# Modulation columns picked by matmul, a gate bias added in PSUM, and a table loaded at another time, in a six-site transformer kernel

## What was changed

Four things. (1) The modulation rows are no longer transposed and then summed: a matmul with a two-column constant (`pick`) does both, its results stay in bank 7 in places of their own, and the additions of the bias read them there. (2) The spatial gate's bias becomes a matmul of one row of ones with the bias row, which opens the accumulation; its eight loads become one, and VectorE's addition goes. (3) ScalarE's copy of the first later modulation row goes behind the query copies, and TensorE's rotation product of the queries behind the key products. (4) GpSimd loads the alibi table after another signal, and the first feed-forward site orders its first weight conversion as the other sites do.

```diff
-        bias_s = sb("b_s_rows", [P, 2, 2, P], first)
+        bsrow = sb("b_s_row", [1, 1024], first)[:, :].rearrange("p (l n) -> p l n", l=2)
...
+        pick = KB[:, C_PICK:C_PICK + 2]
...
-            for gg in range(2):
-                for L in range(2):
-                    for m in range(2):
-                        load(bias_s[gg * 64:(gg + 1) * 64, L, m, :], I["b_s"][L, 2 * m + gg].partition_broadcast(64), "base_loaded")
+            load(bsrow, I["b_s"].rearrange("l g n -> (l g n)").rearrange("(a l n) -> a l n", a=1, l=2), "base_loaded")
...
             pool.wait_ge(*at("final_scaled", 1, 1))
             load(gain_row[:, :], I["norm_gains_2"][0, 1].partition_broadcast(P), "gain_loaded")
-            pool.wait_ge(s_hl, 4)
+            pool.wait_ge(*at("attn", 1, 0, 1))
             load(alibi[:, :, :].rearrange("p h n -> p (h n)"), I["k_alibi"], "alibi_loaded")
...
-                if L == 0:
-                    ada_copy(*ADA_LATER[0])
                 act.wait_ge(*at("conv_out", L, 1))
                 act.wait_ge(*at("q_heads", L, "rope"))
                 A(csg[:, 0, 0:T], B[2][:, 0:T], ACT.Copy).then_inc(*done("q_rope_copied", L))
...
                         A(Q[NOPE:QK, h, T:TT], B[2][h * ROPE:(h + 1) * ROPE, T:TT], ACT.Copy).then_inc(*done("q_unturned_copied", L, h))
+                if L == 0:
+                    ada_copy(*ADA_LATER[0])
...
                 silu(0, f0 + 1, f0 if n else None)
-                if n:
-                    high(a + 6)
-                    hidden_high(0, f0 + 1, None)
-                else:
-                    hidden_high(0, f0 + 1, None)
-                    high(a + 6)
+                high(a + 6)
+                hidden_high(0, f0 + 1, None)
...
-            def ada_summed(L, s):
-
-                dve.wait_ge(*at("ada_T", L, s))
-                dve.reduce_sum(ada[:, L, 2 * s:2 * s + 4, :], B[7][:, :].rearrange("p (b g n) -> p b n g", b=4, g=4)[:, :, 0:2, :], AXX).then_inc(*done("ada_summed", L, s))
-
             def biased(m, b0, b1, stage):
-                TTn(ada[:, m, b0:b1, :], ada[:, m, b0:b1, :], vT[:, m, b0:b1].unsqueeze(2).to_broadcast([P, b1 - b0, 2]), ALU.add).then_inc(*done(stage, m))
+                c = 64 * m + 2 * b0
+                TTn(ada[:, m, b0:b1, :], B[7][:, c:c + 2 * (b1 - b0)].rearrange("p (b v) -> p b v", v=2), vT[:, m, b0:b1].unsqueeze(2).to_broadcast([P, b1 - b0, 2]), ALU.add).then_inc(*done(stage, m))
...
-                    dve.wait_ge(M.sem("base_loaded"), 176)
-                    by_tile = "p (t n) -> p t n"
-                    TTn(SG[:, 6 + m, 0:nq].rearrange(by_tile, n=P), B[4 + m][:, 0:nq].rearrange(by_tile, n=P), bias_s[:, L, m, :].unsqueeze(1).to_broadcast([P, nt, P]), ALU.add).then_inc(*done("sgu_branch", "biased", L, m))
-                for m in range(2):
-                    dve.wait_ge(*at("sgu_branch", "biased", L, m))
-                    TTn(SG[:, 6 + m, 0:nq], SG[:, 6 + m, 0:nq], U[:, m, 0:nq], ALU.mult).then_inc(*done("sgu_branch", L, m))
+                    TTn(SG[:, 6 + m, 0:nq], B[4 + m][:, 0:nq], U[:, m, 0:nq], ALU.mult).then_inc(*done("sgu_branch", L, m))
...
             def ada_transposes(L, s):
 
-                for r in hand_over(7, ("ada_summed", L, s)):
-                    pe.wait_ge(*at(*r))
+                reader = {ADA_START[0]: ("ada_biased", 0, 0), ADA_START[2]: ("ada_biased", 0, 1), ADA_LATER[0]: ("ada_biased", 1, 1), ADA_NEXT[0]: ("gates_biased", 1)}
+                if (L, s) in reader:
+                    for r in hand_over(7, reader[L, s]):
+                        pe.wait_ge(*at(*r))
                 pe.wait_ge(*at("ada_copied", L, s))
                 for q in range(4):
-                    last = tr(B[7][:, q * P:(q + 1) * P], ada_row[:, ADA_ROW[L, s], q * P:(q + 1) * P], ident)
+                    c = 64 * L + 2 * (2 * s + q)
+                    last = mm(B[7][:, c:c + 2], ada_row[:, ADA_ROW[L, s], q * P:(q + 1) * P], pick, start=True, stop=True, skip_group_check=True)
                 last.then_inc(*done("ada_T", L, s))
...
                     b = B[4 + m]
+                    for gg in range(2):
+                        g = 2 * m + gg
+                        mm(b[gg * 64:(gg + 1) * 64, 0:nq].rearrange("p (t n) -> p t n", n=P), ones[0:1, 0:64], bsrow[0:1, L, g * P:(g + 1) * P].unsqueeze(1).to_broadcast([1, nt, P]), start=True, stop=False, skip_group_check=True)
                     for t in range(nt):
...
-                            last = mm(b[gg * 64:(gg + 1) * 64, t * P:(t + 1) * P], VN[:, t, g * 64:(g + 1) * 64], wsT[:, g, :], start=True, stop=True, skip_group_check=True)
+                            last = mm(b[gg * 64:(gg + 1) * 64, t * P:(t + 1) * P], VN[:, t, g * 64:(g + 1) * 64], wsT[:, g, :], start=False, stop=True, skip_group_check=True)
...
-                for r in hand_over(3, ("query_rope", "sin", L)):
-                    pe.wait_ge(*at(*r))
-                pe.wait_ge(*at("q_rope_copied", L))
-                mm(B[3][:, 0:T], swap_all, csg[:, 0, 0:T], start=True, stop=True).then_inc(*done("q_swapped", L))
                 if L == 0:
                     ada_products(*ADA_LATER[1])
                     ada_transposes(*ADA_LATER[0])
...
                     mm(B[4 + p][:, :], w_ukv[:, p * P:(p + 1) * P], kvp, start=True, stop=True).then_inc(*done("k_heads", L, p))
+                for r in hand_over(3, ("query_rope", "sin", L)):
+                    pe.wait_ge(*at(*r))
+                pe.wait_ge(*at("q_rope_copied", L))
+                mm(B[3][:, 0:T], swap_all, csg[:, 0, 0:T], start=True, stop=True).then_inc(*done("q_swapped", L))
```

More of the change, by code:

```diff
@@ L639, in _ @@
                         pool.tensor_tensor(sgate[:, b, :], OB2[:, b, :], OB2[:, b, :], ALU.mult).then_inc(*done("ob_square", n, b))
-                    pool.wait_ge(M.sem("base_loaded"), 176)
+                    pool.wait_ge(M.sem("base_loaded"), 64)
                     for h in range(N_SB):
@@ L1124, in modulation @@
                 if L == 0:
-                    dve.wait_ge(*at("ada_summed", *ADA_START[2 * half]))
-                    dve.wait_ge(*at("ada_summed", *ADA_START[1 + 2 * half]))
+                    dve.wait_ge(*at("ada_T", *ADA_START[1 + 2 * half]))
                 elif half == 0:
-                    for pair in ADA_LATER:
-                        dve.wait_ge(*at("ada_summed", *pair))
+                    dve.wait_ge(*at("ada_T", 1, 6))
                     biased(0, 16, 24, "gates_biased")
-                rows = ada[:, L, 0:16, :].rearrange(ab, a=2)[:, :, lo:lo + 4, :]
+                rows = B[7][:, 64 * L:64 * L + 32].rearrange("p (a b v) -> p a b v", a=2, v=2)[:, :, lo:lo + 4, :]
                 bias = vT[:, L, 0:16].rearrange("p (a b) -> p a b", a=2)[:, :, lo:lo + 4].unsqueeze(3).to_broadcast([P, 2, 4, 2])
@@ L1171, in layer @@
                     scale_rows(("b1", 0), range(4))
-                    ada_summed(*ADA_START[0])
-                    ada_summed(*ADA_START[1])
                     modulation(0, 0)
@@ L1181, in layer @@
                     if L == 0 and c == 5:
-                        ada_summed(*ADA_START[3])
                         modulation(0, 1)
@@ L1188, in layer @@
                     TS(hT[:, c, T:TT], B[XB[L][c]][:, T:TT], adag[:, c, 1:2], ada[:, L, c, 1:2], ALU.mult, ALU.add).then_inc(*done("hT_ready_dve", "b1", L, c))
-                    if L == 0 and c == 3:
-                        ada_summed(*ADA_START[2])
                     if L == 0 and c == 5:
@@ L1211, in layer @@
                 else:
[L1212 to L1217, removed]
+                    taps(CONV_AHEAD - 4)
+                    dve.wait_ge(*at("ada_T", 1, 10))
                     biased(1, 16, 24, "gates_biased")
                     taps(4)
-                dve.wait_ge(M.sem("base_loaded"), 176)
+                dve.wait_ge(M.sem("base_loaded"), 64)
                 dve.wait_ge(*at("kr_summed", L))
@@ L1295, in layer @@
                     dve.wait_ge(*at("u_gated", L, m))
-                    dve.wait_ge(M.sem("base_loaded"), 176)
-                    by_tile = "p (t n) -> p t n"
-                    TTn(SG[:, 6 + m, 0:nq].rearrange(by_tile, n=P), B[4 + m][:, 0:nq].rearrange(by_tile, n=P), bias_s[:, L, m, :].unsqueeze(1).to_broadcast([P, nt, P]), ALU.add).then_inc(*done("sgu_branch", "biased", L, m))
-                for m in range(2):
-                    dve.wait_ge(*at("sgu_branch", "biased", L, m))
-                    TTn(SG[:, 6 + m, 0:nq], SG[:, 6 + m, 0:nq], U[:, m, 0:nq], ALU.mult).then_inc(*done("sgu_branch", L, m))
+                    TTn(SG[:, 6 + m, 0:nq], B[4 + m][:, 0:nq], U[:, m, 0:nq], ALU.mult).then_inc(*done("sgu_branch", L, m))
                 dve.wait_ge(*at("q_rope_copied", L))
                 TTn(csg[:, 1, 0:T], csg[:, 0, 0:T], cos_all, ALU.mult).then_inc(*done("query_rope", "cos", L))
-                if L == 0:
-                    ada_summed(*ADA_LATER[0])
                 dve.wait_ge(*at("q_swapped", L))
@@ L1316, in layer @@
```

(11 more changed lines are left out.)

## What the kernel has to compute

```python
def _spatial_gating(uv, p):
    u, v = uv[..., :SGU_W], uv[..., SGU_W:]
    v = _layernorm(v, p["sgu_ln_g"], p["sgu_ln_b"])
    ...
    mixed = jnp.einsum("gij,bnjgc->bnigc", p["w_s"], vc) + p["b_s"].T[None, None, :, :, None]
    return u * mixed.reshape(b, n, SGU_W)

def _layer(x, xc, c, c_ctx, p, cos, sin, need_ctx_out):
    shift, scale, gate = jnp.split(jax.nn.silu(c) @ p["w_ada"] + p["b_ada"], 3, axis=-1)
    shift_c, scale_c, gate_c = jnp.split(jax.nn.silu(c_ctx) @ p["w_ada"] + p["b_ada"], 3, axis=-1)
    h = _rmsnorm(x, p["norm_g"]) * (1.0 + scale[:, None, :]) + shift[:, None, :]
    ...
    q = jnp.concatenate([q[..., :QK_NOPE], _rope2d(q[..., QK_NOPE:], cos, sin)], axis=-1)
    ...
    x = x + gate[:, None, :] * _branches(hp, attn, p)

def differential_attention(q1, q2, k1, k2, v, lam):
    """(softmax(q1 k1^T + alibi) - lam * softmax(q2 k2^T + alibi)) v, causal, 128-query blocks."""
    ...
```

## Where the time went without the edit

| what | value |
|---|---|
| time, median of 3 runs | 1469.6 us (1467.74 to 1470.21) |
| profiled execution, its time and its span | 1470.21 us and 1468.4 us |
| TensorE busy | 1429.0 us (97%) |
| VectorE, ScalarE, GpSimd busy | 987.3, 701.8, 73.1 us |
| mean granted TensorE clock | 0.996 |
| chain of waits: TensorE, VectorE, DMA, ScalarE | 87%, 5%, 4%, 3% |
| HBM traffic | 241.27 MB read, 165 GB/s over the span |

### Its profile

One profiled execution on the slowest core, in us unless ns is written; L12 is line 12 of the kernel. 1 busy time (PEld: TensorE's weight loads), 2 busy tenths in 40 slices (PEclk: granted clock), 3 DMA queues, 4 the chain that ended last, 5 costly groups with the idle time before them and its releaser, 6 DMA issues.

```text
span 1468.4 us, 22013 instructions
## 1 busy us (share of the span) xinstructions
PE 1429.0 (97%) x8047; PEld 1164.8 (79%) x8047; DVE 987.3 (67%) x1647; ACT 701.8 (48%) x1206; POOL 73.1 (5%) x98
## 2 busy tenths in 40 slices
PE   5999999999999999999999999999999999999998
PEld 2768756868847788888978888888888888788887
DVE  2588445346337677777687777777776876877776
ACT  3433155231336444475665444564444757644444
POOL 0300220100101000000010000000000001000000
PEclk9999999999999999999999999999999999999999
DMA  9622184355225655655443665555665544355662
GB/s 332 212 87 86 58 276 144 104 183 154 94 86 186 225 172 186 206 168 144 146 150 121 200 200 171 193 166 184 199 202 187 173 130 143 130 172 171 197 200 90
DMA packets 197941, 243.28 MB, mean 166 GB/s; under 512 B 4560, under 2 KB 179184, under 8 KB 197744
## 3 DMA queue, kind: packets, MB, share of 16 engines
q1 hardware_dynamic: 194560, 229.43, 48.8%
q0 software_dynamic: 2736, 10.82, 2.1%
q10 hardware_dynamic: 576, 2.10, 0.4%
HBM read 241.27 MB, written 1.05 MB: 165 GB/s over the span
## 4 chain that ended last, share of the span: by engine, by line
PE 87%; DVE 5%; DMA 4%; ACT 3%; issue 2%; SPq 0%; POOL 0%; DVEq 0%; ACTq 0%; POOLq 0%
PE bank L1800 39%; PE bank L2287 19%; PE bank L2288 9%; PE bank L1916 5%; DMA weight_ring<-in_w_ada 2%; DMA weight_ring<-in_w_ffn_up 2%; PE bank L2193 2%; DVE weights_low L1397 1%; PE bank L1781 1%; DVE input_split L1432 1%; ACT weights_high L887 1%; PE bank L2138 1%; PE bank L2061 1%; PE bank L2163 1%; PE bank L2147 1%
## 5 line engine op out<-in xcount | busy, mean ns | idle before, releaser
L1397 DVE TENSOR_TENSOR weights_low<-weight_ring,weights_high 128x1024 fp32r<-128x1024 f32 x328 | 393.9, 1223 | 137.8 <-ACT weights_high L887 137.8
L2287 PE MATMUL bank<-input_split,weights_high 128*128 128x512 f32 x1344 | 479.6, 399 | 1.9 <-DVE input_split L1432 1.6
L887 ACT ACTIVATE weights_high<-weight_ring 128x1024 fp32r<-128x1024 f32 x328 | 335.0, 1048 | 110.7 <-PE bank L1800 62.2
L2288 PE MATMUL bank<-input_split,weights_low 128*128 128x256 f32 x1344 | 377.2, 281 | 0.0
L2287 PEld LDWEIGHTS bank<-input_split,weights_high 128*128 128x128 f32 x1344 | 252.6, 188 | 65.9 <-issue 2.4
L2288 PEld LDWEIGHTS bank<-input_split,weights_low 128*128 128x128 f32 x1344 | 253.9, 189 | 3.0
L1800 PE MATMUL bank<-weights_high,hidden_high 128*128 128x512 f32 x352 | 138.6, 394 | 3.1 <-DVE hidden_low L1506 3.1
L1800 PE MATMUL bank<-weights_low,hidden_high 128*128 128x512 f32 x352 | 138.6, 394 | 0.0
L1800 PE MATMUL bank<-weights_high,hidden_low 128*128 128x512 f32 x352 | 137.7, 391 | 0.0
L955 ACT ACTIVATE silu_gate<-gate_sum 128x256 f32<-128x256 f32 x88 | 36.8, 418 | 206.2 <-DVE gate_sum L1484 203.1
L1800 PE MATMUL bank<-input_split,weights_high 128*128 128x256 f32 x640 | 117.9, 286 | 1.3 <-DVE input_split L1432 1.1
(11 more groups left out here) (327 smaller groups left out, 2071.5 us busy)
## 6 DMA issues: line engine op xcount, KB each, us to landing
weight_ring<-in_w_ffn_gate SPq DMA_DIRECT2D x44, 1024.0 KB, 5.3
weight_ring<-in_w_ffn_up SPq DMA_DIRECT2D x44, 1024.0 KB, 5.3
weight_ring<-in_w_ffn_down SPq DMA_DIRECT2D x44, 1024.0 KB, 5.0
weight_ring<-in_w_in SPq DMA_DIRECT2D x32, 1024.0 KB, 5.3
weight_ring<-in_w_ada SPq DMA_DIRECT2D x24, 1024.0 KB, 6.9
weight_ring<-in_w_out SPq DMA_DIRECT2D x16, 1024.0 KB, 4.9
weight_ring<-in_w_in SPq DMA_DIRECT2D x24, 512.0 KB, 5.1
gain_row<-in_norm_gains POOLq DMA_DIRECT2D x6, 512.0 KB, 4.0
```

The source lines that it names most:

```text
L887: A(unit_in(WH, U), unit_source(U), ACT.Copy).then_inc(s_high, 1)
L1397: TTn(unit_in(WL, U), unit_source(U), unit_in(WH, U).bitcast(F32), ALU.subtract).then_inc(s_low, 1)
L2287: mm(b[:, :].rearrange("p (h n) -> p h n", h=2), unit_in(WH, U)[:, k, :], HX[:, k, :, :], start=(k == 0), stop=False, skip_group_check=True)
L2288: last = mm(b[:, 0:T], unit_in(WL, U)[:, k, :], HH[:, k, :], start=False, stop=(k == KD - 1), skip_group_check=True)
```

## A guess before measuring

The prediction took TensorE, busy 97% of the span, to bound the kernel. Its terms, 4.8 + 0.9 + 0.5 - 4.5 = +1.7 us, gave 1471.3 us, range 1465.5 to 1476.5.

## Timing with the edit

New time over old: 1.0065, so slower.

The changed kernel takes 1478.9 us (median; 1478.02 to 1480.59) beside 1469.85 us before. The ratio is 1.0065, 95% interval 1.0052 to 1.0079, or +7.6 to +11.6 us: slower by 0.65%, and outside the range of the prediction. The profiled execution took 1477.26 us with a span of 1475.4 us, 7.0 us more than before. Its page gives TensorE 6.2 us more work (1429.0 us before) and VectorE 5.2 us less (987.3 us before).

A forecast was written before the change was run, and what follows sets the result against it.

The forecast's parts named there:

- late copy: Layer 0 before attention: ScalarE's modulation copy behind the query copies idles TensorE some 3.6 us, within +4.8 us.
- bias on TensorE: Spatial gate: bias matmuls add about 1.8 us in layer 0, within its +4.8 us, and 0.9 us in layer 1.
- small matmuls in place of transposes: Layer 1: two-column matmuls keep the transposes' weight loads, +0.5 us; nothing counted for the removed reductions.
- the same effect: First feed-forward site: granted clock falls to 0.94 and 0.89 in two stretches of 10 us, worth 1.7 us.
- the prediction's way to 1466 us: Layer 0: the late copy costs nothing because loads were the bound anyway; near 1466 us; chance of faster 0.24.
- The early table: First feed-forward site: alibi table loaded from about 449 us falls into a gap of the queues, -4.5 us.
- its way to a slower kernel, 1476 us: First feed-forward site: early table crowds second weight loads, stall moves, only additions are left; chance of slower 0.36.

## Review

### Why the prediction was wrong

The forecast was 1471.3 us, +1.7 us, from four terms: +4.8 us for layer 0 (a late copy and a bias on TensorE), +0.9 us for the bias in layer 1, +0.5 us for small matmuls in place of transposes, -4.5 us for a table loaded earlier. The kernel took 1478.9 us, +9.6 us by the ratio (7.6 to 11.6).

The step that failed is the price of the work added on TensorE: the prediction had 3.2 us for it (1.8 + 0.9 us for the bias, 0.5 us for the small matmuls), and it measured +8.5 us. The main cause of the slower kernel is that work was moved from VectorE, busy for 67% of the span, to TensorE, which is busy for 97% and bounds the kernel. Alone in the kernel before, that moved work cost +8.5 us (6.5 to 10.6). In its trace the stretch from the first projection to the attention of layer 1 is 5.4 us longer, and the first projection starts 3.0 us later; whether that late start is typical is open. The second cause is a late copy, that of a PSUM bank of modulation products, which ScalarE now makes only after the query copies: +4.3 us alone (2.8 to 5.6), and 4.8 us came back when only the copy was put back in the changed kernel. The alibi table, loaded by GpSimd at the start of the first feed-forward site instead of in the middle of it, won 5.0 us alone (3.2 to 6.8). These three runs add to +7.8 us, just inside the interval of what was measured.

- **Small matmuls in place of transposes: the term was mis-sized.** The prediction said that the weight loads stay and gave +0.5 us. The loads did not stay: in the trace a float32 transpose has one load per block, the float32 matmul two, 96 in all instead of 48, at 192 ns median instead of 141 ns. Four blocks take 0.79 us in the chain of waits where the transposes took 0.44 us, although each has 2 columns to multiply and not 128; so the loads seem to set the pace, which no run here separates. That adds 2.0 us between the first projection and the attention of layer 1 in the trace of the kernel with this alone, and it measured +3.7 us (2.1 to 5.3). The Trainium skill, "TensorE: Matmul & The Clock Gate", section "LDWEIGHTS (loading the stationary operand)", has the load go by columns, 128 / 1.2 or an estimated 107 ns for one. The trace comes near that in pace, with 0.79 us for eight, 99 ns each, though one load's own record lasts 192 ns.
- **The bias on TensorE: right in kind, mis-sized.** The prediction took 1.8 us in layer 0 and 0.9 us in layer 1 from the time per column of the matmuls beside it; its own row reads 1.97 us for as many columns. The rows show +2.16 us in layer 0 and +1.31 us in layer 1. Alone it measured +5.3 us (3.5 to 7.2). In that kernel's profiled execution the granted clock fell to 0.85 for 10 us behind the bias matmuls, which use one row of the array, and the next matmuls took 1.6 us longer. Undone in the changed kernel it gave back only 0.6 us of time, although in its trace the stretch from the first projection to the attention of layer 1 became 5.0 us shorter (1.4 us of that by faster products behind the late copy); there the first projection started later, at 43.39 instead of 40.52 us. The intervals leave room for 3.5 us, so this does not contradict the rows.
- **The late copy: the mechanism was right, one cost was left out.** The prediction had TensorE idle for some 3.6 us until the copy empties the bank, with the next modulation products from 201.7 us; they began at 201.23 us after a wait of 3.56 us. It also said that the loads shift with it, and the wait for weights did move from 214.69 to 221.94 us. What was left out: the clock was granted at 0.57 behind the wait, and the products took 3.32 us instead of 1.86 us in the chain. The Trainium skill, "TensorE: Matmul & The Clock Gate", section "HAM oscillation — how this bites in real kernels", says that waits between short groups of matmuls make them start at the lower clock. This trace agrees, with the 0.57, but it need not happen each time: of four traces with this wait (3.13 to 3.56 us) the products took 3.32 and 3.38 us in two and 1.93 us in the other two. The prediction had the same effect in its rows, in the first feed-forward site, and used it only there. That the copy costs nothing because the loads are the bound, the prediction's way to 1466 us, is refuted by the +4.3 us of the copy alone.
- **The rotation product of the queries: not priced, and it cost nothing.** Moved behind the key products, its 0.43 us fell into a time in which TensorE had waited for ScalarE: that wait is 0.20 us in the changed kernel where it was 0.72 us, and the product is no longer on the chain of waits in layer 0.
- **The early table: right alone, while in the changed kernel a wait remained.** Alone it won 5.0 us and removed every TensorE wait in the first feed-forward site between 470 and 520 us. In the changed kernel the up-weights of the second pair, loaded beside the table, landed after 12.65 us and TensorE waited 1.85 us near 474 us. The prediction had named this as its way to a slower kernel, 1476 us: the early table crowds the second pair of weight loads and the wait moves to another place. That came true in part; the added work, not this, took the time beyond 1476 us. The part of the trace behind the attention of layer 1 became only 2.4 us shorter, but in the traces of the four other kernels with the late table that part differs by as much (1029.96 to 1032.37 us), so how much of the 5.0 us was lost is not shown. The new order of the two conversions there is not the reason for the wait: with the old order it moved to 500 us, with slow matmuls behind it, and no time came back. Nor is it the late copy or the bias alone: with either undone the up-weights landed after 12.6 and 12.8 us and TensorE still waited 1.7 and 1.9 us. With the table alone those weights landed after 11.7 us. Why they land a microsecond later in the changed kernel is open.

Open, too, is how the +8.5 us divide at the start of layer 0. The first projection began between 40.05 and 41.25 us in the four traces of the kernels that keep the transposes, and between 40.52 and 44.21 us in the six of those with the two-column matmuls, late in two. So few traces do not show that the small matmuls make it late.

### What to carry to other kernels

TensorE was busy for 97% of the span here, and the work that VectorE gave up to it cost +8.5 us, 5.4 us of them in plain durations. So price such work by its instructions and weight loads in the trace, and not by its columns alone. When a copy that empties a buffer is moved in its engine's program, look for who fills that buffer next. Count a possible slower clock behind each new wait on TensorE, at the price that the profile shows elsewhere: here it came in two of four traces, at 1.4 us.

### What the runs showed of the hardware

- In the kernel with the bias alone, the granted clock fell to 0.85 from 190 to 200 us, though TensorE was busy for all 10.00 us. What it did before was eight matmul instructions with one-row weights, among full ones. Four other traces with the same instructions kept the clock at 1.00 there.
- The start of a program can differ by microseconds. In two kernels whose program is the same up to there, the one with all the added work alone and the changed one, the clock before the first projection was granted at 0.50 and at 0.89 (36 to 40 us), and the projection began at 44.21 and 40.52 us.
